# Rows of the moving operands of own-token products padded to a multiple of four floats

### What does this kernel compute?

```python
h = rmsnorm(x, w['norm1_g'])
proj = h @ w['w_in']                    # u, v, pool, q, k, v, z, conv inputs, gates
...
for i, y_i in enumerate((y_a, y_b, y_c, y_d)):
    gate = jax.nn.sigmoid(gate_raw[..., i * D_MODEL:(i + 1) * D_MODEL])
    merged = merged + gate * (y_i @ w['w_branch'][i])
x = x + merged @ w['w_out']
h2 = rmsnorm(x, w['norm2_g'])
up = h2 @ w['ffn_up']
g_ff, u_ff = jnp.split(causal_dwconv(up_ext, w['ffn_conv_w'], w['ffn_conv_b']), 2, axis=-1)
x = x + (jax.nn.silu(g_ff) * u_ff) @ w['ffn_down']
y = rmsnorm(x, final_norm_g)
```

### Which lines change?

The tiles `h_own`, `p_d`, `yT`, `mT`, `CT_far`, `mg` and `h2` are allocated with rows of the next multiple of four floats (136 for 134, 152 for 150, 132 for 130), and every use goes through a view of the old width. Shapes and number of instructions stay as written; the distance between rows changes, and with it the address of what is allocated behind.

```diff
--- before.py
+++ after.py
@@ -60,6 +60,7 @@
 E0 = H0 - BEFORE
 EP = SEQ - E0
 EW = BEFORE + O
+OS, EWS, PRS = (-(-n // 4) * 4 for n in (O, EW, PR))
 KEYS = SEQ + PAST + NQ
 
 QUAD = 32
@@ -245,7 +246,7 @@
     warm = sb(top, "warm", [P, 1])
     ones = sb(top, "ones", [P, P])
     w_raw = sb(top, "w_raw", [P, NRAW, KD, P])
-    h_own = sb(top, "h_own", [P, KD, EW])
+    h_own = sb(top, "h_own", [P, KD, EWS])[:, :, 0:EW]
     kT = sb(top, "kT", [P, 2, KEYS])
     V = sb(top, "V", [P, NSLOT + NPG + 1, 256])
     u = sb(top, "u", [P, 2, O])
@@ -261,7 +262,7 @@
     c_ext = sb(top, "c_ext", [P, 2, CW])
     p_ext = sb(top, "p_ext", [P, 2, PW])
     p_w = [sb(top, f"p_w{n}", [P, 2, PW]) for n in range(2)]
-    p_d = sb(top, "p_d", [P, 2, O])
+    p_d = sb(top, "p_d", [P, 2, OS])[:, :, 0:O]
     q_o = sb(top, "q_o", [P, 2, O])
     q_s = sb(top, "q_s", [P, 2, NSM])
     q_z = sb(top, "q_z", [P, NH, P])
@@ -285,13 +286,13 @@
     r1a.close()
     r1b = ExitStack()
     gates = sb(r1b, "gates", [P, KD, 4, O])
-    yT = sb(r1b, "yT", [P, KD, O])
+    yT = sb(r1b, "yT", [P, KD, OS])[:, :, 0:O]
     v_tok = sb(r1b, "v_tok", [P, 3, CMW])
     h0T = sb(r1b, "h0T", [P, 2, P])
     xdt = sb(r1b, "xdt", [P, NSLOT + 1 - FAR, NH, HD])
     b_tok = [sb(r1b, f"b_tok{n}", [P, 256]) for n in range(2)]
     xw = [sb(r1b, f"xw{n}", [P, NH, HD]) for n in range(2)]
-    mT = [sb(r1b, f"mT{n}", [P, NH, PR]) for n in range(2)]
+    mT = [sb(r1b, f"mT{n}", [P, NH, PRS])[:, :, 0:PR] for n in range(2)]
     L = [sb(r1b, f"L{n}", [P, NH, PR]) for n in range(2)]
     R = [sb(r1b, f"R{n}", [P, NH, PR]) for n in range(3)]
     Rs = sb(r1b, "Rs", [P, NH, NQ])
@@ -306,7 +307,7 @@
     etot = sb(r1b, "etot", [P, ND - D_TOT, 8])
     w_far = sb(r1b, "w_far", [P, FAR, NH])
     S_far = sb(r1b, "S_far", [P, 2, P])
-    CT_far = sb(r1b, "CT_far", [P, NH, PR])
+    CT_far = sb(r1b, "CT_far", [P, NH, PRS])[:, :, 0:PR]
     yd = sb(r1b, "yd", [P, 2, O])
     st_out = sb(r1b, "st_out", [P, 2, 2, P])
     prs = sb(r1b, "prs", [P, NSLOT + NPG + 1, QUAD])
@@ -315,14 +316,14 @@
     r1b.close()
     r1c = ExitStack()
     sb(r1c, "gates_kept", [P, KD, 4, O])
-    sb(r1c, "yT_kept", [P, KD, O])
+    sb(r1c, "yT_kept", [P, KD, OS])
     prod = [sb(r1c, f"prod{n}", [P, 4, O]) for n in range(2)]
-    mg = sb(r1c, "mg", [P, KD, O])
+    mg = sb(r1c, "mg", [P, KD, OS])[:, :, 0:O]
     x1 = sb(r1c, "x1", [P, KD, O])
     sq1 = sb(r1c, "sq1", [P, KD, O])
     rs1 = sb(r1c, "rs1", [P, O])
     sq_acc = sb(r1c, "sq_acc", [P, O])
-    h2 = sb(r1c, "h2", [P, KD, O])
+    h2 = sb(r1c, "h2", [P, KD, OS])[:, :, 0:O]
     r1c.close()
     r1d = ExitStack()
     cvt = [sb(r1d, f"cvt{n}", [P, 2, O]) for n in range(2)]
```

### Where does the old version spend its time?

The page is one execution under the profiler, slowest core; times in us unless marked ns, Lnnn a source line. Parts: engine busy times, 40 slices in busy tenths (PEclk is TensorE's granted clock), DMA queues, the critical chain, the costliest instruction groups (busy, mean ns, idle before and its releaser), DMA issues.

```text
span 391.9 us, 7824 instructions; the slowest of 8 cores (389.6 to 391.9 us)
## 1 busy us (share of the span) xinstructions
PE 380.3 (97%) x3119; PEld 368.7 (94%) x3119; DVE 193.2 (49%) x470; ACT 146.6 (37%) x313; POOL 73.0 (19%) x140
## 2 busy tenths in 40 slices
PE   8899999999999989999999999999999999999992
PEld 8799999999999979987999899999999999999992
DVE  1798448784043842545774104424666666620002
ACT  3883405431289033342562134135333333331111
POOL 1016511485024650020000005320000000000001
PEclk9999999999999999999999999999999999999998
DMA  6979011043139754655585458988889989898941
GB/s 179 318 221 319 14 55 54 2 133 98 54 108 304 226 185 137 193 160 162 170 241 162 162 199 264 279 295 283 285 273 290 294 291 294 283 285 294 294 164 56
DMA packets 24915, 79.16 MB, mean 202 GB/s; under 512 B 3788, under 2 KB 5968, under 8 KB 24752
## 3 DMA queue, kind: packets, MB, share of 16 engines
q1 hardware_dynamic: 24448, 78.01, 62.9%
q0 software_dynamic: 288, 0.53, 0.5%
q10 hardware_dynamic: 144, 0.14, 0.1%
HBM read 77.43 MB, written 1.23 MB: 201 GB/s over the span
## 4 chain that ended last, share of the span: by engine, by line
PE 90%; DMA 3%; DVE 2%; ACT 1%; issue 1%; SPq 1%; POOLq 0%; DVEq 0%; ACTq 0%
PE ps_pj L613 39%; PE ps_pj L1043 10%; PE ps_pj L595 8%; PE ps_pj L597 8%; PE ps_pj L596 8%; PE ps_aux L601 4%; PE ps_pj L975 4%; PE ps_pj L963 3%; DMA w_raw<-in_wstream 3%; PE ps_y L601 2%; PE ps_st L601 1%; PE ps_aux L881 1%; PE ps_aux L792 1%; PE ps_aux L621 0%; SPq L517 0%
## 5 line engine op out<-in xcount | busy, mean ns | idle before, releaser
L613 PE MATMUL ps_pj<-h_own,w_raw 128*128 128x134 f32 (+2 forms) x672 | 83.6, 279 | 0.0
L613 PEld LDWEIGHTS ps_pj<-h_own,w_raw 128*128 128x128 f32 x672 | 79.9, 189 | 2.4 <-issue 1.8
L613 PE MATMUL ps_pj<-h,w_raw 128*128 128x134 f32 x704 | 81.0, 277 | 0.0
L613 PEld LDWEIGHTS ps_pj<-h,w_raw 128*128 128x128 f32 x704 | 80.8, 189 | 0.0
L595 PE MATMUL ps_pj<-h_hi,w_hi 128*128 128x344 f32 (+2 forms) x160 | 51.8, 324 | 1.4 <-DVE h_lo L1426 0.6
L597 PE MATMUL ps_pj<-h_hi,w_lo 128*128 128x344 f32 (+2 forms) x160 | 50.4, 315 | 0.0
L596 PE MATMUL ps_pj<-h_lo,w_hi 128*128 128x344 f32 (+2 forms) x160 | 50.3, 315 | 0.0
L1290 ACT ACTIVATE cvt<-up,pv 128x134 f32<-128x134 f32 x44 | 22.0, 499 | 51.4 <-DVE up L1821 51.4
L1043 PE MATMUL ps_pj<-acts,w_raw 128*128 128x132 f32 x352 | 39.9, 276 | 0.0
L1043 PEld LDWEIGHTS ps_pj<-acts,w_raw 128*128 128x128 f32 x352 | 39.8, 190 | 0.0
L595 PEld LDWEIGHTS ps_pj<-h_hi,w_hi 128*128 128x128 f32 x160 | 30.1, 188 | 2.8 <-DVE h_lo L1426 1.3
(11 more groups left out here) (314 smaller groups left out, 556.7 us busy)
## 6 DMA issues: line engine op xcount, KB each, us to landing
w_raw<-in_wstream SPq DMA_DIRECT2D x131, 512.0 KB, 5.1
x_in<-in_xT SPq DMA_DIRECT2D x4, 688.0 KB, 10.7
x_in<-in_xT SPq DMA_DIRECT2D x4, 344.0 KB, 8.3
w_raw<-in_w_v SPq DMA_DIRECT2D x1, 1056.0 KB, 12.6
cst<-in_cst SPq DMA_DIRECT2D x1, 540.0 KB, 8.9
x<-in_x_own SPq DMA_DIRECT2D x1, 536.0 KB, 6.5
w_raw<-in_wstream SPq DMA_DIRECT2D x2, 256.0 KB, 10.9
out_y<-h SPq DMA_DIRECT2D x1, 402.0 KB
```

Of the source, the lines that this page charges most:

```text
L613: last = mm(dst, raw_of(g)[:, k, :], x[:, k, :], start=k == 0, stop=k == KD - 1)
```

### How fast was the old version?

| what | value |
|---|---|
| time, median of 3 runs | 394.87 us |
| span of the profiled execution, slowest core | 391.9 us |
| spans of the 8 cores | 389.6 to 391.9 us |
| mean granted TensorE clock of the cores | 0.992 to 0.998 |
| TensorE products, busy | 380.3 us (97%) |
| weight loads, busy | 368.7 us (94%) |
| VectorE, ScalarE, GpSimd busy | 49%, 37%, 19% |
| chain that ended last, share of TensorE | 90% |
| DMA moved | 79.16 MB, mean 202 GB/s |
| busy share of the DMA engines, 290 to 335 us | 0.92 |

### What was expected?

TensorE was taken to set the time, busy for 97% of the span; nothing came off it, and the split output store added +0.2 to +1.4 us, likeliest about +0.4, hence 395.2 us, range 393.0 to 396.3.

### Did it help?

The kernel now needs 1.1% more time.

The change makes the kernel slower: 399.29 us (median of 6 runs) against 394.80 us for the kernel before, run beside it. Leaving out a disturbed run of 417.08 us, in which two cores had a lower clock, the ratio is 1.0107, with a 95% interval of 1.0089 to 1.0124, so the loss is 3.5 to 4.9 us.

The account below looks back on a forecast made before the run.

Parts of the forecast that it names:

- TensorE gains nothing from padded rows: Products of h2, acts and mg: h2 to acts 1.015, as their columns, so nothing is taken off TensorE.
- The strongest way to the other side: h_own products: 9.2 ns excess on 608 records is misalignment; 5.6 us go, ending near 389.7 us; faster by over 0.2%: 0.22.
- the small products slipped in between: In h_own's stage: small products of other shapes, held to cause its 124.3 ns a record.
- The place of the cost: Final store of y from h2: 1,024 packets of 536 bytes for 256, wholly on the path.
- The failed step: the size of that term: Final store of y: 23 to 42 ns a packet, 1.5 to 2.7 us for 1.3; adds 0.2 to 1.4, likeliest 0.4.
- the shares of 11.9% and 4.2%: Tail before the change: the two output queues' shares of 16 engines in 8 us, about 118 and 42 ns a packet.

### Why was the prediction wrong?

The prediction was 395.2 us with a range up to 396.3 us; the kernel took 399.29 us.

- **TensorE gains nothing from padded rows: right but for 0.3 us.** The argument was that products on rows 536 bytes apart and on rows 528 bytes apart already ran at the same time per column, 115.1 and 113.4 ns a record for 134 and 132 columns. After the change the records of h_own, acts and mg take the same busy time to the digit, and h2's 704 take 80.7 us for 81.0, a gain that comes and goes with the padding of h2 on every core. With every tile but h2 padded the kernel took 395.39 us against 395.03 us, ratio 1.0013 (0.9992 to 1.0033).
- **The strongest way to the other side did not happen.** It was that the 9.2 ns by which a record of h_own exceeds one of h2 is a price of misaligned rows, worth 5.6 us. The group of 608 records has 75.6 us before and after on the slowest core (75.6 to 77.3 over the cores before, 75.6 to 77.1 after, with its rows aligned). So the excess is not that; whether it is the small products slipped in between, as the prediction held, no run shows.
- **The place of the cost: right.** Padding h2 splits the packets of the output store, and the store lies open at the end. The padding of h2 alone made the kernel 5.7 us slower (400.70 against 395.03 us). With all the padding kept, but the output given rows as wide as the padded ones and whole rows stored, so that the packets are long again, it took 394.14 us against 394.65 us.
- **The failed step: the size of that term.** It was sized as 0.2 to 1.4 us, likeliest 0.4, by a price per packet of 23 to 42 ns worked out from the packets of 3,216 and 1,072 bytes. It measured about 4.4 us. The price of a packet depends on where it is written. With 1,024 packets of 512 bytes at multiples of 512 bytes of the output (six of the 134 columns left out) a packet of the larger store took 27 ns, and the kernel 394.52 us against 394.65 us. The same 1,024 packets at 24 bytes past multiples of 536 took 79 ns each, and the kernel 398.47 us against 394.74 us. A line through two large packets says nothing of this. One end of each large packet is off a multiple of 64 bytes too, but there are 256 of them in place of 1,024, and they show no cost: the old store takes 3.6 us from issue to end in the kernel before and 3.3 us with all tiles but h2 padded, and one in multiples of 64 bytes 3.3 us.
- **What the count alone is worth: near the forecast.** The aligned packets keep the 16 engines busy for 1.74 us where the old store has 1.46 us, and their last one ends 0.4 us later behind the issue. The unaligned ones of the change need 4.4 us (medians of 8 cores). A slip in the sum changes little: the shares of 11.9% and 4.2% are of a view of 9 us, not 8, so the engines were busy for 1.45 us before and not 1.3, and the term would have been 0.0 to 1.2 us.
- **The missing term: the wait behind the last packet.** The sum counted only the time in which the 16 DMA engines are busy. Over the 8 cores the median from the issue to the last packet grew by 2.9 us, and the wait from there to the end of the core grew from 1.2 to 3.1 us. On core 7, the slowest, that wait grew from 0.9 to 3.7 us.

So the main cause of the slowdown is that padding h2 turned 256 long packets of the final store into 1,024 of 536 bytes at multiples of 536 bytes of the output in device memory, most of which begin and end off multiples of 32 bytes. On core 7 the write rate fell from some 300 GB/s to some 70 to 110, and from the store's issue to the end of a core it took 8.0 us instead of 3.6 (medians of 8 cores), with nothing left to hide it. Giving the output tensor the same padded rows removes all of it. That the address decides is shown by the two runs with 512-byte packets. Whether it is the end off a multiple of 32 or 64 bytes, or the crossing of a larger boundary such as 512 bytes, stays open.

Two pages of the Trainium skill bear on this. "DMA: Bandwidth & Descriptors", section "Specifications", gives 512 bytes as the least transfer at line rate, with read-modify-write below it. The run with 512-byte packets at multiples of 512 agrees (278 to 295 GB/s in all full slices of core 4). The runs with 512 and 536 bytes at unaligned addresses do not: they are no shorter and fall to 65 and to 73 GB/s on the cores shown, so size alone does not decide. "Collectives: The Full Stack", section "Rules for kernel authors", asks for the buffers of collectives to be aligned to 32 bytes, to keep the hardware from read-modify-write. The runs that lost time agree in direction, as each has many small packets that begin or end off a multiple of 32; no run here shows a read-modify-write as such, or whether 32 bytes is the grain.

### What carries over to other kernels?

Before padding a tile, look at every transfer that reads or writes it: two spare floats in a row break a contiguous run of rows into one packet per row. If the tile must be padded, pad the tensor on the other side as well and move whole rows, or keep small packets at multiples of 512 bytes, the one alignment of small packets that was tried here and cost nothing. And size a store at the end of a kernel by the time from its issue to the end of the wait, not by engine time per packet: of the time that the split packets added, about 2 us lay behind the last packet and about 3 us ahead of it.

### What did the runs show of the hardware?

- Small unaligned writes do not run slowly from the start. In the DMA views of cores 7 and 4 of the runs that lost time, the rate is 261 to 306 GB/s for the first two or three full slices of 0.3 us and soon falls to less than half. Other cores of the same runs hold the rate longer: in the kernel after, core 0 kept 288 to 313 GB/s for five slices, nearly to its last packet, and yet ended 7.0 us behind the issue, against 3.25 us before. With 536-byte packets at multiples of 576, four of the eight cores stayed near 300 GB/s and still ended 4.8 to 6.7 us behind the issue. So a steady packet rate does not mean that the store was cheap. It looks as if something takes in the first writes and then drains them more slowly; that is an inference. Whether it is shared by the cores was not tried; all eight issued within some 5 us in each run, each by its own clock.
- The wait behind the last packet is part of the price: 0.9 us with long packets and 3.7 us with the split ones on the same core. With 1,024 aligned packets it was 0.8 us (median of 8 cores), so it goes with the addresses and not with the count. The Trainium skill, "DMA: Bandwidth & Descriptors", section "Latency and other measured facts", puts most of a transfer's fixed cost in the confirmation from the target memory, and has it grow with the load on that memory. The wait did grow here; that load on the memory made it grow is not shown.
- One unaligned end per packet already costs most of it: 536 bytes at multiples of 576 cost 3.4 us (398.02 less 394.65), and 536 bytes at multiples of 536, where seven in eight begin and seven in eight end off a multiple of 64, cost 4.2 us (0.0107 of 394.8) with all tiles padded and 5.7 us with h2 alone. The intervals of the first two touch; the medians from issue to end, 6.0 against 8.0 and 8.8 us, point to a graded cost. The runs do not tell whether the grain is 32, 64 or more bytes.
- TensorE's float32 moving rows may begin 8 bytes off a multiple of 16 almost for free: 115.1 ns a record of 134 columns with every second row off, 114.6 ns (80.7/704) with none, on all cores of every kernel, and 113.4 ns for 132 columns.
